# The exponents of an SSD block: row terms copied by DMA into the moving operand, and the sum of two decay matrices on GpSimd

**Profiler page.** The page is one execution under the profiler, slowest core; times in us unless marked ns, Lnnn a source line. Parts: engine busy times, 40 slices in busy tenths (PEclk is TensorE's granted clock), DMA queues, the critical chain, the costliest instruction groups (busy, mean ns, idle before and its releaser), DMA issues.

```text
span 757.5 us, 13080 instructions; the slowest of 8 cores (746.8 to 757.5 us)
## 1 busy us (share of the span) xinstructions
PE 699.0 (92%) x4406; PEld 368.2 (49%) x4406; DVE 365.6 (48%) x747; ACT 329.5 (43%) x626; POOL 257.9 (34%) x243
## 2 busy tenths in 40 slices
PE   0589999999999997997989999999999999999995
PEld 0456455655565553555554544444444444444442
DVE  1337216354689989477676312122112210078766
ACT  1237449669787365968586311111111110032211
POOL 4011230077465868867949930100000000000000
PEclk9889899899999999998989999999999999999998
DMA  8899922119483093983004972694443330322121
GB/s 175 123 261 146 172 53 27 30 37 140 76 120 51 1 172 110 280 164 112 1 29 54 169 111 27 87 111 56 55 57 56 55 55 3 82 86 112 56 83 57
DMA packets 62321, 69.21 MB, mean 91 GB/s; under 512 B 6160, under 2 KB 51888, under 8 KB 62256
## 3 DMA queue, kind: packets, MB, share of 16 engines
q0 software_dynamic: 46752, 38.36, 36.4%
q1 hardware_dynamic: 15504, 30.01, 12.2%
HBM read 98.32 MB, written 8.40 MB: 141 GB/s over the span
## 4 chain that ended last, share of the span: by engine, by line
PE 82%; DMA 6%; ACT 4%; issue 4%; DVE 2%; POOL 1%; ACTq 0%; DVEq 0%; SPq 0%; POOLq 0%
PE psum L440 80%; DMA arena<-w_in 4%; ACT arena L454 3%; PE psum L507 3%; DMA arena<-x 1%; DVE arena L474 1%; ACT L454 1%; POOL arena L474 1%; DVE arena L481 1%; DVE arena L486 1%; POOL arena L501 0%; DVE arena L491 0%; DVE psum L474 0%; ACTq L329 0%; DVEq L329 0%
## 5 line engine op out<-in xcount | busy, mean ns | idle before, releaser
L440 PE MATMUL psum<-arena 128*128 128x512 bf16 (+7 forms) x4200 | 669.9, 318 | 41.9 <-DMA arena<-w_ada 22.5
L440 PEld LDWEIGHTS psum<-arena 128*128 128x128 bf16 (+2 forms) x4200 | 339.4, 100 | 365.9 <-issue 69.5
L454 ACT ACTIVATE arena<-psum 128x512 bf16<-128x512 f32 (+2 forms) x228 | 128.6, 588 | 238.2 <-PE psum L440 226.0
L474 POOL TENSOR_TENSOR arena<-arena 128x512 bf16<-128x512 bf16 (+3 forms) x154 | 199.1, 1316 | 91.4 <-ACT arena L454 37.4
L454 ACT ACTIVATE arena<-arena 128x512 bf16<-128x512 f32 (+7 forms) x256 | 133.7, 545 | 137.2 <-DVE arena L486 68.1
L474 DVE TENSOR_TENSOR arena<-arena,psum 128x512 bf16<-128x512 bf16 (+3 forms) x115 | 83.8, 737 | 219.5 <-PE psum L440 200.9
L474 DVE TENSOR_TENSOR arena<-psum,arena 128x512 f32<-128x512 f32 (+3 forms) x116 | 71.9, 632 | 35.7 <-PE psum L440 31.3
L454 ACT ACT_TABLE_LOAD x34 | 43.6, 1283 | 27.2 <-PE psum L440 17.1
L474 DVE TENSOR_TENSOR psum<-psum,arena 128x512 f32<-128x512 f32 x56 | 37.3, 694 | 27.6 <-PE psum L440 22.1
L507 PE MATMUL psum<-arena 128*128 128x128 f32 (+2 forms) x206 | 36.5, 326 | 7.6 <-ACT arena L454 3.6
L454 ACT ACTIVATE arena<-psum,arena 128x512 bf16<-128x512 f32 (+1 forms) x48 | 33.4, 708 | 21.8 <-PE psum L440 18.0
(11 more groups left out here) (19 smaller groups left out, 66.8 us busy)
## 6 DMA issues: line engine op xcount, KB each, us to landing
arena<-w_ada POOLq DMA_DIRECT2D x12, 1024.0 KB, 19.0
arena<-x SPq DMA_DIRECT2D x6, 1024.0 KB, 14.5
arena<-w_in POOLq DMA_DIRECT2D x6, 1024.0 KB, 14.2
arena<-x SPq DMA_DIRECT2D x12, 512.0 KB, 6.2
arena<-w_gate POOLq DMA_DIRECT2D x11, 512.0 KB, 6.4
arena<-w_up POOLq DMA_DIRECT2D x11, 512.0 KB, 8.0
y<-arena SPq DMA_DIRECT2D x11, 512.0 KB, 2.6
arena<-w_down POOLq DMA_DIRECT2D x5, 1024.0 KB, 8.7
```

Of the source, the lines that this page charges most:

```text
L440: return P.op(PE, lambda e: e.matmul(out, lhsT=lhsT, rhs=rhs, start=start, stop=stop), [lhsT, rhs], [out], c)
L454: return P.op(ACT, lambda e: e.activation(out=out, in_=in_, func=func, **kw), [in_] + [v_ for v_ in (bias, scale) if isap(v_)], [out] + ([ ...
L474: return P.op(veng(eng), lambda e: e.tensor_tensor(out=out, in0=in0, in1=in1, op=op), [in0, in1], [out], vcost(eng, out, [in0, in1]))
```

**Old kernel.**

| | before |
|---|---|
| time, median of 2 | 783.46 us (782.74 to 784.18) |
| profiled execution, its own time | 758.54 us |
| its span on the slowest core (core 5) | 757.5 us |
| TensorE matmul busy | 699.0 us (92%) |
| VectorE busy | 365.6 us (48%) |
| ScalarE busy | 329.5 us (43%) |
| GpSimd busy | 257.9 us (34%) |
| chain that ended last | TensorE 82%, DMA 6%, ScalarE 4%, issue 4%, VectorE 2%, GpSimd 1% |

**Computes.**

```python
def chunked_scan(q, k, v, log_a, s0, inclusive):
    cum = jnp.cumsum(log_a.astype(f32).reshape(b, h, n, CHUNK), axis=-1)
    mask = (idx[:, None] >= idx[None, :]) if inclusive else (idx[:, None] > idx[None, :])
    decay = jnp.exp(jnp.where(mask, cum[..., :, None] - cum[..., None, :], -jnp.inf))  # (b,h,n,C,C)
    scores = jnp.einsum('bhnid,bhnjd->bhnij', qc, kc) * decay
    intra = jnp.einsum('bhnij,bhnje->bhnie', scores, vc)
...
y, ss_f, ss_b = bidir_scan(cm, bm, xsf * dt_f[..., None], xsf * dt_b[..., None], la_f, la_b, s_ssd0[0], s_ssd0[1])
```

**Modification.** The selector that fed the row terms is gone. In its place stand two buffers `RB` of 128 rows and 2048 columns (16 terms by 128 tokens). Rows 0 to 95 hold, once and for all, the selector of the column terms; rows 96 to 98 are filled for each block by three DMA transfers, which lay the 16 row terms of one bf16 part, from 16 partitions of `rsT`, end to end in one row. Rows 96 to 127 of `rsT` are set to one. So one 512-column matmul per bank, with `rsT` as weights over all 128 rows, gives the column and the row terms together. The sum of both directions' decays goes from VectorE to GpSimd.

```diff
-    cp(cstS[:, 1024:5120].rearrange("p (a m) -> p a m", a=32), msk[:, 256:288].unsqueeze(2).to_broadcast([128, 32, 128]), eng=POOL)
+
+    RB = [cstS[:, 1024 + i * 2048:3072 + i * 2048] for i in range(2)]
+    for i in range(2):
+        cp(RB[i].rearrange("p (a m) -> p a m", a=16), msk[:, 272:288].unsqueeze(2).to_broadcast([128, 16, 128]), eng=POOL)
+    memset(rsT[96:128, :], 1.0)
     MF4, MB4 = cstS[:, 0:512], cstS[:, 512:1024]
-    selrow = cstS[:, 1024:3072].rearrange("p (a m) -> p a m", a=16)
-    selbias = cstS[:, 3072:5120].rearrange("p (d n) -> p d n", d=2)
@@ -1054,6 +1056,8 @@
         W = WB[kb]
+        for s in range(3):
+            dma(SP, RB[kb][96 + s:97 + s, :].rearrange("p (a m) -> p a m", a=16), rsT[s * 32:s * 32 + 16, tok:tok + 128], "rb%d_%d" % (kb, s))
         for g in range(2):
             mm(PS(5, 128, g * 128), BT[:, g, tok:tok + 128], CT[:, g, tok:tok + 128], True, True)
         for d in range(2):
@@ -1061,11 +1065,10 @@
             for half in range(2):
                 bank = 3 + half
                 mm(PS(bank), ident_b[:], Md, True, False)
-                mm(PS(bank), rsT[0:96, tok:tok + 128], selbias[0:96, d, half * 512:(half + 1) * 512], False, False)
-                for h in range(4):
-                    mm(PS(bank, 128, h * 128), selrow[0:96, d * 8 + half * 4 + h, :], rsT[0:96, tok:tok + 128], False, h == 3)
+                c_ = (d * 2 + half) * 512
+                mm(PS(bank), rsT[:, tok:tok + 128], RB[kb][:, c_:c_ + 512], False, True)
                 act(W[d][:, half * 512:(half + 1) * 512], PS(bank), AF.Exp)
-        tt(W[0][:], W[0][:], W[1][:], ALU.add)
+        tt(W[0][:], W[0][:], W[1][:], ALU.add, eng=POOL)
```

**Predicted.** TensorE was taken to bound the decay blocks; with its work cut, GpSimd at about 75 us would pace a window near 79 us. Saving 6 to 7 us there and one after gave 776 us, 8 in 10 between 763 and 790.

**Outcome.** Slower: a run takes 2.2% more time than it did.

The changed kernel is 1.0218 times as slow as the kernel before (95% interval 1.0147 to 1.0289). The 783.46 us shown for the kernel before come from executions in which one die ran at a lower clock, and the ratios leave such executions out; undisturbed, the kernel before takes about 757 us, so the loss is about 16 us.

A forecast was written before the change was run, and what follows sets the result against it.

The forecast's parts named there:

- The removed matmuls: Decay blocks: sixteen 128-column matmuls fewer per block, 192 in all, take away 19.3 us of TensorE busy time.
- TensorE bounds the stage: Decay blocks, 176.4 to 261.7 us: TensorE, busy 85.2 of 85.3 us, sets the pace; 16.6 us of its work goes.
- The transfers were said to hide: Row copies per block: three in sequence, about 10 us, mostly hidden behind two block periods of 14 to 18 us.
- The sum on GpSimd: Sum of both directions: 2.2 us per block, 26 us over twelve; GpSimd rises to about 75 us, the longest engine.
- The waits of 20.7 and 8.1 us: GpSimd's waits on TensorE and VectorE, placed in the 176.4 to 261.7 us window; so it will not pack perfectly.
- The strongest way to the other side: Decay blocks: late copies make TensorE wait 2 us in ten blocks, GpSimd pacing; saving gone, about 795 us.
- a slower kernel: Whole kernel: slower by over 2%, given a chance of 0.08.

**Why the prediction was wrong.**

The forecast was a gain of about 1% (776 us, counted from 783.46 us); the kernel lost 2.2%. The main cause is the chain of three dependent DMA transfers per block: it makes the blocks' decays late and costs 1.0 to 1.45%. The sum on the slower GpSimd costs another 0.8 to 1.3%, and the matmuls that were removed give back only 0.5%. Averaged over the eight cores of the profiled executions, the last block's VectorE product starts at 268.3 us in the kernel before, 279.3 us in the change, 280.0 us with the chain and the sum on VectorE, and 267.3 us with the transfers issued together and the sum on VectorE. With the sum alone on GpSimd it starts at 268.7 us, so the lateness comes from the chain, and the sum costs its time in another way. The kernels measured, with the kernel before as 1:

| row terms | sum on VectorE | sum on GpSimd |
|---|---|---|
| 192 row matmuls | 1 | 1.0083 |
| three transfers, one after the other | 1.0130 | 1.0218 (the change) |
| three transfers, issued together | 0.9985 | 1.0115 |
| no transfers (terms left out) | 0.9951 | |

Along one path: removing the matmuls -0.5%, laying the rows by transfers +0.3%, chaining them +1.45%, moving the sum +0.9%; together +2.2%. By the intervals, the two differences that end at the change itself (0.9% for the sum, 1.0% for the chain) are uncertain by about 0.8%, the others by 0.2 to 0.5%.

**The removed matmuls were priced too high.** The prediction took 19.3 us, the busy time of their group, as TensorE time that would go. With the matmuls alone removed, TensorE's busy time fell by 8.0 us and the kernel by 3.7 us. The groups of pipelined matmuls overlap: the busy times of all groups of the kernel before add up to 783.2 us, and the engine's own is 699.0 us.

```profile
L440 PE MATMUL psum<-arena 128*128 128x512 bf16 x2588 | 599.4, 383 | 10.6 <-DMA arena<-w_in 4.8 <-ACT arena L454 4.6 <-DVE arena L474 0.9
L440 PE MATMUL psum<-arena 128*128 128x128 bf16 x456 | 44.9, 227 | 7.2 <-DVE arena L481 3.0 <-POOL arena L474 2.4 <-ACT arena L454 1.5
```

Without the 192, the first group rises to 607.5 us because the 48 wide matmuls have moved into it: 8.1 us for them, where their own group had shown 17.6 us.

**"TensorE bounds the stage" was too strong.** The prediction took TensorE for the limit of the decay blocks, so that less work for it would shorten them by 6 to 7 us. It was busy 85.2 of 85.3 us from 176.4 to 261.7 us, but much of that was projection matmuls that the scheduler wove into the gaps between blocks. They are a fixed stock. When the blocks ask for less, the stock is used up earlier, and TensorE idles in the blocks or in the retention part behind them: with the matmuls alone removed its idle time from 155 to 365 us rose from 13.4 to 18.5 us. The stretch in which TensorE works for 27.44 us without a break, at the end of that part, starts at 356.19 us in the kernel before and at 352.34 us with the matmuls alone removed. First the kernel before, then that one:

```profile
356.19 27.44 PE L440 MATMUL psum<-arena 128*128 128x512 bf16 x159
```

```profile
352.34 27.44 PE L440 MATMUL psum<-arena 128*128 128x512 bf16 x159
```

**The transfers were said to hide, and did not.** The prediction saw that the three transfers of a block run one after the other, and put them at 3.2 us each, 10 us in all, against 14 to 18 us of two blocks. Between 176 and 245 us, with weight loads on the DMA engines, their median was 5.2 us and the longest took 10.4 us. The six chains of three that ended in that stretch on core 0 took between 11 and 26 us from the first issue to the last landing, against the 14 to 18 us of two blocks that should cover them. The longest, from 192.5 to 218.5 us, feeds the block that ends behind the hole, whose product starts at 230.0 us. Later, with the engines nearly free, they land in 1.6 us:

```profile
arena<-arena SPq DMA_DIRECT2D x12, 4.0 KB, 1.6
```

The Trainium skill ("DMA: Bandwidth & Descriptors", section "Queues, rings and completion order") says that each DMA engine takes turns between its queues, a packet at a time. By that, a small transfer would not wait for a whole weight load in front of it; the trace of the change agrees, since a row transfer issued at 200.75 us landed 5.8 us later, at 206.55 us, while a 1 MB load of w_ada issued before it, at 196.71 us, landed only at 210.0 us.

The trace of the changed kernel shows the lateness under another name. TensorE waits for the transfers themselves for 0.6 us, because the order places the blocks late: none ends between 205.1 and 230.0 us, six are bunched after 249 us, and TensorE waits for VectorE and ScalarE instead (26.3 us in their two largest groups from 155 to 365 us on core 5, 5.5 us in the same two before). With the same chain but an order that believed in short transfers, TensorE of the slowest core stood 22.1 us in front of them and the kernel took 1.0351 of the time before. With the three issued together and the sum on VectorE the loss was gone (0.9985).

**The sum on GpSimd was sized well and priced wrongly.** It took 2.12 us (2.2 estimated) against 1.18 us on VectorE. But GpSimd was not to be priced by whether its total still fits: the prediction let that total rise to 75 us of the window from 176.4 to 261.7 us and pace it, and it was busy 65.5 of 85.3 us there, far from full. (The waits of 20.7 and 8.1 us that the prediction placed in this window run to 282 us; up to 261.7 us they are 15.9 and 7.1 us.) The sum stands between ScalarE's exponential and VectorE's product, and the same in-order queue makes the state updates and issues the weight loads. Moved alone, it cost 0.8%: VectorE's waits on GpSimd from 155 to 285 us rose from 4.4 to 11.5 us and TensorE's on VectorE, from 155 to 365 us on core 5, from 1.1 to 8.6 us. In the change, VectorE's waits on GpSimd are 15.7 us:

```profile
DVE arena L474 <- POOL arena L474: 15.7, 8, 4.0
```

With the three transfers issued together, moving the sum cost 1.3%, and the first load of w_ada in the stage went out at 200.90 us instead of 172.00 us; in the change it goes out at 168.13 us, and TensorE's waits from 155 to 365 us on core 5 hold none on a weight load, so late weight loads are no part of that kernel's loss.

**The strongest way to the other side** was that the copies land late behind the weight loads, with GpSimd pacing the blocks, and that TensorE waits 2 us for them in each of ten blocks. The lateness was named rightly. The direct wait of TensorE came only where the order did not foresee the lateness (22.1 us, against 0.6 us in the change), and a slower kernel was given too small a chance.

What stays open: each kernel has its own order, so the cost of an operation and that of the order made around it are not separated, apart from the kernel in which only the scheduler's cost for the transfers was changed. That holds for issuing the transfers together too, since the scheduler then plans one transfer instead of three. How the 0.8% to 1.3% of the sum divides between VectorE's waits, the order and, with the transfers issued together, late weight loads was not measured. TensorE's clock may take a part, which was not split off: from 285 to 365 us, where TensorE idles more, its mean granted clock on core 5 is 0.89 after and 0.94 before, a mean of stretches at 2.4 and at 1.2 GHz.

**What to carry to other kernels.**

An engine that is 100% busy with interleaved filler work is no proof that removing its work shortens the stage: ask what the stage would be without the filler. Price a removal by the engine's own busy total, not by the sum of groups whose busy times overlap, and price an added step by what it does to the chain and to the in-order queue it joins, not by whether the engine's total still fits. Small transfers that write separate rows of one buffer should not be ordered against each other by a coarse dependency tracker: chaining three of them under load cost 1.0 to 1.45% here, and issuing them together, with the order that the scheduler made for that, took it back.

**What was not expected of the hardware.**

A 4 KB transfer from one part of SBUF to another landed in 1.6 us at the median when the DMA engines were nearly idle and in 5.2 us while weight loads ran, three times as long. And 192 matmuls of 128 columns, which their group shows with 101 ns of busy time each (19.3 us over 192), took only 42 ns each off TensorE's total (8.0 us over 192) when they were removed. The sum of 1024 columns on VectorE took from 0.68 to 2.12 us in the kernel before (mean 1.18 us). In the kernel with the transfers issued together and the sum on VectorE, the three sums on core 5 that ran while GpSimd did nothing took 0.68 us each. So GpSimd's 2.12 us are 1.8 times VectorE's mean and 3.1 times its fastest.
